# Sample state products of an mLSTM core on four row quarters instead of two row halves

**Profile.** One profiled execution on the slowest core, in us unless ns is written; L12 is line 12 of the kernel. 1 busy time (PEld: TensorE's weight loads), 2 busy tenths in 40 slices (PEclk: granted clock), 3 DMA queues, 4 the chain that ended last, 5 costly groups with the idle time before them and its releaser, 6 DMA issues.

```text
span 2304.7 us, 29697 instructions
## 1 busy us (share of the span) xinstructions
PE 1804.5 (78%) x10221; PEld 986.0 (43%) x10221; DVE 1471.7 (64%) x3451; ACT 1057.0 (46%) x2720; POOL 679.9 (30%) x617
## 2 busy tenths in 40 slices
PE   8997999897986888998889777766666666666666
PEld 6775887566974555555554333331111111111110
DVE  3235363564556777777788766676666676666754
ACT  3242233554444566656445744444434344343443
POOL 0710000000002433433344334344443444433441
PEclk9998999898997999998999988897667667767666
DMA  5251421344737999999999999999999999999996
GB/s 168 73 156 46 138 80 58 118 143 157 251 122 273 415 414 416 414 414 416 407 408 415 406 418 418 418 418 417 422 421 421 417 408 421 421 420 417 409 418 280
DMA packets 168220, 741.53 MB, mean 322 GB/s; under 512 B 16017, under 2 KB 46805, under 8 KB 94216
## 3 DMA queue, kind: packets, MB, share of 16 engines
q0 software_dynamic: 82944, 604.02, 63.5%
q1 hardware_dynamic: 85128, 135.67, 17.5%
HBM read 719.55 MB, written 16.66 MB: 319 GB/s over the span
## 4 chain that ended last, share of the span: by engine, by line
DMA 40%; PE 15%; ACT 7%; DVE 6%; issue 2%; POOL 0%; ACTq 0%; POOLq 0%; DVEq 0%
DMA lower<-in_experts,upper 39%; PE bank L2533 8%; PE bank L2047 6%; DVE lower L2380 4%; ACT upper L2455 1%; ACT upper L2451 1%; ACT L2448 1%; PE bank L2044 1%; DMA upper<-in_experts,upper 1%; ACT upper L2448 1%; ACT L2434 1%; DVE upper_w_split L1930 0%; ACT upper_w_split L1843 0%; DVE lower L2395 0%; PE bank L2503 0%
## 5 line engine op out<-in xcount | busy, mean ns | idle before, releaser
L2533 PE MATMUL bank<-lower,upper 64*64 64x512 f32 x4016 | 715.5, 799 | 335.8 <-ACT upper L2455 335.0
L2380 DVE SCALAR_TENSOR_TENSOR lower<-lower 128x1024 f32<-128x1024 f32 x502 | 614.6, 1224 | 334.9 <-DMA lower<-in_experts,upper 334.1
L2308 POOL DMA_INDIRECT lower<-in_experts,upper x502 | 546.4, 1089 | 791.9 <-PE bank L2533 760.6
L2047 PEld LDWEIGHTS bank<-upper_x_split,upper_w_split 128*128 128x128 f32 x2688 | 397.0, 203 | 183.3 <-ACT upper_w_split L1843 87.4
L2533 PEld LDWEIGHTS bank<-lower,upper 64*64 64x64 f32 x4016 | 129.2, 160 | 806.9 <-ACT upper L2455 763.8
L2047 PE MATMUL bank<-upper_x_split,upper_w_split 128*128 128x320 f32 (+1 forms) x2688 | 443.8, 321 | 38.6 <-ACT upper_w_split L1843 13.4
L2448 ACT ACTIVATE upper<-upper 128x1 f32<-128x1 f32 x576 | 115.8, 201 | 614.6 <-DVE lower L2380 522.6
L279 PE MATMUL bank<-upper_w_split,upper_x_split 128*128 128x512 f32 (+1 forms) x912 | 211.5, 394 | 2.8 <-ACT upper_x_split L507 1.7
L2308 POOL DMA_INDIRECT upper<-in_experts,upper x74 | 81.5, 1102 | 437.5 <-DVE upper L2362 291.2
L2455 ACT ACTIVATE upper<-lower,upper 128x64 f32<-128x64 f32 x576 | 200.4, 348 | 19.1
L2451 ACT ACTIVATE upper<-upper 128x1 f32<-128x1 f32 x576 | 169.8, 295 | 55.0 <-ACT upper L2448 2.3
(11 more groups left out here) (278 smaller groups left out, 1799.5 us busy)
## 6 DMA issues: line engine op xcount, KB each, us to landing
upper<-in_w_in SPq DMA_DIRECT2D x36, 512.0 KB, 3.6
lower<-in_w_pq SPq DMA_DIRECT2D x64, 256.0 KB, 7.6
lower<-in_w_in SPq DMA_DIRECT2D x64, 256.0 KB, 8.0
lower<-in_w_in SPq DMA_DIRECT2D x28, 512.0 KB, 3.6
upper<-in_state_C SPq DMA_DIRECT2D x8, 1024.0 KB, 8.5
out_C_s<-upper SPq DMA_DIRECT2D x16, 512.0 KB, 4.1
lower<-in_experts,upper POOLq DMA_INDIRECT x502, 16.1
lower<-in_x_prompt SPq DMA_DIRECT2D x8, 512.0 KB, 6.4
```

Of the source, the lines that this page charges most:

```text
L2047: ins = pe.matmul(self.bank(g, j)[:, 0:n], w[:, j * P:(j + 1) * P], self.xs[:, xp, k, 0:n], **flags)
L2308: pool.indirect_dma_start(ring[place(n)], None, I["experts"], bass.IndirectOffsetOnAxis(numbers[:, g, k:k + 1], 0)).then_inc(arrived[place ...
L2380: dve.scalar_tensor_tensor(out=u, in0=u, scalar=1.0, in1=xn2[:, tile_of(g), :], op0=ALU.mult, op1=ALU.mult, accum_out=dots[:, g % 2, k:k + ...
L2533: ins = pe.matmul(sums_of(c)[i][j * QUAD:(j + 1) * QUAD, :], diag[half, n % NDIAG, :], ring[place(n)][half, D + j * GRP:D + (j + 1) * GRP] ...
```

**Old kernel.**

- median of 3 runs: 2317.17 us (2311.31 to 2318.55)
- profiled execution, its own time: 2306.5 us
- profiled execution, span: 2304.7 us
- TensorE busy (matmul): 1804.5 us, 78%
- VectorE busy: 1471.7 us, 64%
- ScalarE busy: 1057.0 us, 46%
- chain that ended last: DMA 40%, TensorE 15%, ScalarE 7%, VectorE 6%
- mLSTM core: about 412 to 550 us of the span

**Computes.**

```python
wk = jnp.exp(b[..., -1:] - b + ii - m_new[..., None])
dec = jnp.exp(b[..., -1] + m - m_new)
C_new = dec[..., None, None] * C + jnp.einsum('bhsd,bhsv->bhdv', ki * wk[..., None], vi)
n_new = dec[..., None] * n + jnp.einsum('bhs,bhsd->bhd', wk, ki)
```

**Modification.** The 128 partitions are treated as four quarters of 32. Each of two mask planes (`batch_quads`) keeps one sequence on each quarter, so that a plane serves four sequences; the quarters hold sequences 0, 4, 2, 6 (plane 0) and 1, 5, 3, 7 (plane 1). A product reads 32 rows in place of 64, and four neighbouring blocks take the four row quarters. The order of the blocks follows, and the two stores of a head take every second sequence in place of four neighbouring ones. `batch_quads` adds two columns to the constant table, which stands first in the arena of buffers, and the old mask stays for the retention stage.

```diff
--- before.py
+++ after.py
@@ -61,6 +61,9 @@
 LAST_TOK = TOK - FIRST_TOK
 
 
+QUAD_FIRST = (0, 4, 2, 6)
+
+
 def _log_gamma():
     return np.log1p(-np.exp2(-5.0 - np.arange(H, dtype=np.float32))).astype(np.float32)
 
@@ -113,6 +116,8 @@
     lane = np.arange(P)[:, None]
     t["batch_pairs"] = (lane % NS // TS == 2 * np.arange(NB // 2)[None, :] + lane // NS).astype(np.float32)
 
+    quad = lane // (NS // 2)
+    t["batch_quads"] = np.concatenate([lane % NS // TS == m + np.array(QUAD_FIRST)[quad] for m in range(2)], 1).astype(np.float32)
     t["fold2"] = np.concatenate([np.concatenate([np.eye(NS), np.eye(NS)], 0), np.zeros((P, P - NS))], 1)
     t["iota16"] = np.broadcast_to(np.arange(TOPK, dtype=np.float32)[None, :], (P, TOPK))
     where, at, parts = {}, 0, []
@@ -1195,7 +1200,7 @@
     prob_s, qh_s, kw_s, yb_s, wkd_s = A.take(H, NS), A.take(H, 2, NS), A.take(H, DH), A.take(H, NE), A.take(2 * H)
     nT_in, nT_out = A.take(2, NB * H), A.take(2, H + NB * H)
     decm, decB = A.take(NB, H), A.take(NB, H)
-    kz = A.take(NB // 2, DH, at=0)
+    kz = A.take(2, DH, at=0)
     names = ("loads0 loads1 stored stored_h0 stored_h1 own act_own diagA bcA mx diagM "
              "w_en diagW picked bcM bcW scores kturned expo wkd masked dwT probs qh kw y ycopied kv C_new var root ydone "
              "yturned hm qz kz decm dec_done dec_in n_turned n_in n_out n_out_turned n_out_rows n_col ml "
@@ -1218,7 +1223,7 @@
 
     def sample_block(i):
 
-        return 2 * (i // 4) + i % 2, i // 2 % 2
+        return i // 8 + QUAD_FIRST[i % 4], i // 4 % 2
 
     def of(c, prompt, sample):
         return sample if c == NCH else prompt
@@ -1243,7 +1248,7 @@
                 for part in range(2):
 
                     sp.wait_ge(S["Cs_new"], 2 * NB * h + NB * (part + 1))
-                    some = slice(part * NB // 2, (part + 1) * NB // 2)
+                    some = slice(part, NB, 2)
                     for e in range(2):
                         sp.dma_start(C_out[h][:, some, e, :], Cs[:, h % 2, some, e, 0:DH]).then_inc(S[f"stored_h{h % 2}"], 16)
                 sp.wait_ge(S["n_col"], h + 1)
@@ -1306,8 +1311,8 @@
                     act.wait_ge(S["kv_s"], 2 * NB * h)
                 else:
                     act.wait_ge(S["kw_twice"], 2)
-                for pair in range(NB // 2):
-                    ins = act.activation(kz[:, pair, :], kw_s[:, h, :], ACT.Copy, scale=T["batch_pairs"][:, pair:pair + 1])
+                for m in range(2):
+                    ins = act.activation(kz[:, m, :], kw_s[:, h, :], ACT.Copy, scale=T["batch_quads"][:, m:m + 1])
                 ins.then_inc(S["kz"], 1)
 
             def copy_sample_output(h):
@@ -1666,12 +1671,12 @@
                 pe.wait_ge(S["v_twice"], 16)
                 for i in range(2 * NB):
                     s, e = sample_block(i)
-                    lanes = slice(s % 2 * NS, (s % 2 + 1) * NS)
+                    lanes = slice(i % 4 * NS // 2, (i % 4 + 1) * NS // 2)
                     if i < 4:
                         pe.wait_ge(S["C_new"], 2 * H * (h + 1) - 3 + i)
                     else:
                         pe.wait_ge(S["Cs_new"], 2 * NB * h + i - 3)
-                    pe.matmul(kv_bank(i), kz[lanes, s // 2, e * P:(e + 1) * P], v[lanes, NCH, h, :],
+                    pe.matmul(kv_bank(i), kz[lanes, i // 8, e * P:(e + 1) * P], v[lanes, NCH, h, :],
                               start=True, stop=True).then_inc(S["kv_s"], 1)
 
             def turn_h(c):
```

**Effect.** New time over old: 1.0049, so close to no change.

The changed kernel took 2320.81 us (median of 20 runs, 2315.3 to 2328.79), the kernel before 2309.13 us (20 runs, 2305.83 to 2318.55). The ratio is 1.0049 with a 95% interval from 1.0038 to 1.006: it is slower by 11.7 us in the medians, and the forecast was no change.

The account below looks back on a forecast made before the run. The prediction took VectorE's updates to pace the mLSTM stage and arriving expert rows most of the rest. TensorE's gain and ScalarE's saved copies moved nothing, so about 0 us summed to 2316 us, range 2309 to 2323 us.

Parts of the forecast that it names:

- no change: Whole kernel: 2316 us as before, chance 0.83 same, 0.09 faster, 0.08 slower.
- lands in its idle time: mLSTM products: the gain on TensorE moves nothing; TensorE's L1674 stood idle 0.8 us until an update freed a bank.
- VectorE paces the updates: mLSTM stage, each head: sixteen state updates in 6.37 us, one per 0.40 us, number and shape unchanged.
- its sum was about 0 us: All terms of the change together: about 0 us, at most 1 us of gain.
- four quarters let four products run side by side where two did: Sample's products on TensorE: four row quarters can overlap four; the first four blocks took 1.29 us before.
- ScalarE's saved copies: Each mLSTM head: two of four mask copies go, saving about 0.8 us, which only lengthens a 1.24 us wait.
- The rival that the prediction named: Expert-row gathers: shifted buffers land slower, 1% of 16.1 us on 502 gathers, half showing, 40 us; slower had chance 0.08.

**Why the prediction was wrong.**

**The main cause.** The narrower products let TensorE's granted clock fall to its 1.2 GHz level during and behind each head's products. Work of full height that follows, and on which VectorE and then the next head wait, runs at half speed: the eight transposes of the keys took 1.94 us where they took 1.06. From the first state update to the last copy of the stage, 95.83 us became 102.50. Narrowing the products from 64 to 32 rows in the kernel before, and nothing else, gave the half clock, 104.74 us for that stretch and a ratio of 1.0037 (1.0022 to 1.0051). The whole change with products of 64 rows gave full clock, 95.84 us and a ratio of 1.0005 (0.9991 to 1.0018). In the two traces with 32 rows and nothing added the mean clock during a head's updates lay between 0.57 and 0.87 in all eight cases; in the three with 64 rows it was 1.00 in all twelve. Nor is it a matter of the traced executions: the mean granted clock of a whole execution, as the median of all of a kernel's, was 0.839 with the 32 rows alone (11 executions) and 0.840 with the whole change (20), against 0.846 before (28) and 0.847 with the whole change at 64 rows (12).

**The step that failed.** The prediction held that whatever four row quarters change on TensorE lands in its idle time, because VectorE paces the updates, and its sum was about 0 us. It judged TensorE's side by the duration of the products alone. It had no term for the clock of the work behind them. That narrower products would let the clock fall wasn't to be read from the trace of before, where it stood at 1.00 through all four heads' products. That the clock can fall in this stage was to be read there: behind the last head's products, where TensorE had work for 3.4 of 8.3 us, it was 0.52, and eight transposes took 1.97 us. The prediction didn't weigh the clock even as a rival. The missing term measured 6.7 us in the traced run, of which 5.3 us lie behind the products and 1.4 us in the updates. The other premise, that four quarters let four products run side by side where two did, didn't show either: the first four blocks took 1.29 us in both kernels.

**A hit of the range by luck.** 2320.81 us lies in the forecast range of 2309 to 2323 us only because that range was laid around the median of three runs of the kernel before, 2317.17 us. Twenty runs of it gave 2309.13 us, and no change would have been that; the forecast of no change missed by 11.7 us, and its mechanism had no part that makes the kernel slower in this stage.

**Profile busy time doesn't show the cause.** While VectorE worked off the first head's sixteen blocks, TensorE was busy 5.02 us with products of 64 rows, and 5.54 us with products of 32 rows after the clock had begun to fall. More busy time went with a lower clock. The Trainium skill (TensorE: Matmul & The Clock Gate, Part 1: The HAM clock gate) says that the gate sets its ratio by how busy the array has recently been and that the two states are 1.2 and 2.4 GHz. The two levels agree with the traces, which show 0.50 and 1.00. On the first point this case doesn't agree if busy is taken as the profile counts it; what the gate counts no run here shows.

**The steps that held.** VectorE paces the updates at 0.40 us each at full clock: with the quarters' masks and order but 64 rows the sixteen took 6.36 us against 6.37. That faster products would have had nothing to give is argued from this pace; no run had faster ones. ScalarE's saved copies moved nothing. They shrank from 1.71 to 0.91 us, the wait behind them grew from 1.24 to 2.00 us, and in the run that kept this saving with 64 rows, at full clock, it grew to 1.94 us while the kernel stayed at 1.0005.

**The last head bears out how the cost arises.** Behind its products the clock was low in the kernel before too (0.52, and 0.50 after), and the eight transposes there took 1.97 us in both. So nothing was left to lose behind it, and it added only 0.23 us, all in the updates.

**The rival that the prediction named.** It was that the eight-byte shift of the buffers slows the gathers of expert rows. Two unused columns in the table of the kernel before gave 1.001 (0.9995 to 1.0024), with an unchanged stretch of 95.83 us. The shift is not the main cause.

**What stays open.** The medians differ by 11.7 us and the stretch of the state updates accounts for 6.7 us in the one traced run of the changed kernel. That run's time (2315.32 us) was near the lowest of its twenty; the run with only the narrower products, traced once too, lost 8.9 us in the stretch, and its median stands 9.25 us above that of before. Where the low clock begins and ends may vary from run to run. The shift may also have a share: the run with two unused columns leaves it up to 0.24%, the whole change with 64 rows up to 0.18% (4 us). From the first gather to the end, the traces without the shift took 1593.4 and 1594.5 us, the four with it 1595.1 to 1596.6 us; with one trace per kernel that is a hint and no more. Why narrower products let the clock fall is not shown either.

**What to carry to other kernels.**

Before making matrix products shorter in height so that more of them fit side by side, look at who paces the stretch and at the granted clock of what follows: if another engine paces it, faster products have little to give, and the clock of the next full products can be lost, as here. A forecast for TensorE needs a clock term for the work behind the change, even where the changed instructions keep their duration and busy time. To test it, alter only the rows of the products, and compare the granted clock and one untouched instruction behind them (here eight transposes, 1.06 or 1.94 us).

**What the runs showed of the hardware that was not expected.**

- Four quarters were no faster than two halves here. The first four blocks (eight instructions) took 1.29 us with 32 rows and 1.29 us with 64, all at full clock. Their eight weight loads took 0.88 us with 32 rows and 0.89 us with 64. The Trainium skill (TensorE: Matmul & The Clock Gate, Part 3: Packing small matmuls — row/col tiling) describes products on different row groups that overlap almost wholly; in these rows a gain of four quarters over two halves isn't to be seen.
- Full products in between did not hold the clock reliably. With one product of 128 rows and 128 columns behind every second narrow one, the clock was 1.00 during the updates of two heads and 0.61 and 0.71 in the others, although TensorE was busy 11.04 of 11.20 us in the one at 0.61.
